# Masked softmax of the attention tiles: mask added by TensorE, bias and extremum in one VectorE operation, normalisation by diagonals in the transposes

## The edit

Queries, the bias table and the masks change sign, so that the logits are stored negated. TensorE adds the mask to the logits in PSUM with a product of the identity and the mask. One VectorE operation adds the bias, writes the logits and finds their minimum. ScalarE's exponential reads them with scale -1. VectorE only inverts the sum; ScalarE scales the identity by the inverse, and the transposing product with that diagonal also normalises. ScalarE copies the gate rows of the norm instead of VectorE. The load of x moves from the projection's fourth chunk to the first query chunk, and the plan of the beats is changed.

```diff
-    c["causal"] = np.where(np.arange(P)[None] <= np.arange(P)[:, None], 0, NEG)
+    c["causal"] = np.where(np.arange(P)[None] <= np.arange(P)[:, None], 0, -NEG)
...
+    t_sel, t_inv, t_dg, u_gc = (sem(k) for k in ("t_sel", "t_inv", "t_dg", "u_gc"))
+    inv_diag = lambda n: rel[:, n % 2, 0:P]
...
-    for t, b in ((1, 19), (2, 56), (3, 106)):
+    for t, b in ((1, 19), (2, 58), (3, 108)):
...
-        put(b2, 1.2 if t == 1 else 0.75, *att(t))
-        b3 = b2 + (6 if t == 1 else 9)
+        put(b2, 2 if t == 1 else 1, *att(t))
+        b3 = b2 + (4 if t == 1 else 7)
...
-        put(b5 + 1, 1.5 if t == 1 else 1.25 if t == 2 else 1, *qs)
-        b6 = b5 + (13 if t == 1 else 16 if t == 2 else 19)
+        put(b5 + 1, 1.3 if t == 1 else 1, *qs)
+        b6 = b5 + (15 if t == 1 else 19)
...
-        put((61, 116, 168, 249)[t], 1.5, *[("fload", t, j) for j in range(3)])
+        put((61, 118, 168, 249)[t], 1.5, *[("fload", t, j) for j in range(3)])
...
                 elif kind == "y" and k == 3:
                     sp.wait_ge(t_ga, t + 1)
                     mixed(gbt[:, :, :], 1, t, z_tl)
                     sp.wait_ge(t_merge, 2 * (t + 1))
+                elif kind == "query" and k == 0:
                     vectors(t)
...
             def logits(n):
+                    pe.wait_ge(t_sel, t + 1)
                 if n >= 2:
                     pe.wait_ge(t_add, n - 1)
-                nc.tensor.matmul(bank(n % 2, widths[t]), qbt[:, h, :], kTp[:, h // GQ, 0:widths[t]], start=True, stop=True).then_inc(t_lg, 1)
+                nc.tensor.matmul(bank(n % 2, widths[t]), qbt[:, h, :], kTp[:, h // GQ, 0:widths[t]], start=True, stop=False)
+                nc.tensor.matmul(bank(n % 2, widths[t]), ident[:, :], selp[:, 0:widths[t]], start=False, stop=True).then_inc(t_lg, 1)
             def flip(n):
-                pe.wait_ge(t_norm, n + 1)
+                pe.wait_ge(t_dg, n + 1)
...
-                    last = nc.tensor.transpose(bank(2 + n % 2, P, P, P * s), pw[:, n % 4, P * s:P * s + P], ident[:, :])
+                    last = nc.tensor.matmul(bank(2 + n % 2, P, P, P * s), pw[:, n % 4, P * s:P * s + P], inv_diag(n), start=True, stop=True)
...
             def exponent(n):
-                act.wait_ge(t_max, n + 1)
+                act.wait_ge(t_add, n + 1)
...
+            def inverse(n):
+                act.wait_ge(t_inv, n + 1)
+                if n >= 2:
+                    act.wait_ge(t_tr, n - 1)
+                nc.scalar.activation(inv_diag(n), ident[:, :], ACT.Copy, scale=mx[:, n % 4, 3:4]).then_inc(t_dg, 1)
...
                 elif kind == "att":
+                    if 1 <= k <= 4:
+                        inverse(H * t + 2 * k - 2)
+                        inverse(H * t + 2 * k - 1)
                     if k < 4:
                         exponent(H * t + 2 * k)
                         exponent(H * t + 2 * k + 1)
...
+                elif kind == "norm" and k == 0:
+                    r = rowsof(t)
+                    act.wait_ge(u_bc, 5 * t + 1)
+                    nc.scalar.activation(h2[0:r, :], SPAN(2, 0, D, r), ACT.Copy).then_inc(u_gc, 1)
...
-            def normalise(n):
-                t = n // H
+            def invert_sum(n):
                 dve.wait_ge(t_exp, n + 1)
-                p = pw[:, n % 4, 0:widths[t]]
-                c.step(nc.vector.reciprocal(mx[:, n % 4, 3:4], mx[:, n % 4, 2:3]))
-                c.step(nc.vector.tensor_scalar(p, p, mx[:, n % 4, 3:4], None, ALU.mult), t_norm)
+                c.step(nc.vector.reciprocal(mx[:, n % 4, 3:4], mx[:, n % 4, 2:3]), t_inv)
             def add_bias(n):
...
-                c.step(nc.vector.tensor_tensor(l, bank(n % 2, w), bt[:, h, SEQ - w:SEQ], ALU.add), t_add)
-                c.step(nc.vector.tensor_tensor(l, l, selp[:, 0:w], ALU.add))
-                c.step(nc.vector.tensor_reduce(mx[:, n % 4, 1:2], l, AX.X, ALU.max, negate=True), t_max)
+                if n >= 2:
+                    dve.wait_ge(t_exp, n - 1)
+                c.step(nc.vector.tensor_tensor_reduce(out=l, in0=bank(n % 2, w), in1=bt[:, h, SEQ - w:SEQ], scale=1.0, scalar=-MARK,
+                                                      op0=ALU.add, op1=ALU.min, accum_out=mx[:, n % 4, 1:2]), t_add)
...
                     dve.wait_ge(w_use, use_at[("y", t, KD - 1)] + 1)
-                    dve.wait_ge(u_bc, 5 * t + 1)
-                    c.step(nc.vector.tensor_copy(h2[0:r, :], SPAN(2, 0, D, r)))
+                    dve.wait_ge(u_gc, t + 1)
```

More of the change, by code:

```diff
@@ L312, in _ @@
             dve.wait_ge(m_t5ps, 1)
-            c.step(nc.vector.tensor_copy(t5row[:, 0:512], bank(6, 512, H)), m_t5row)
-            c.step(nc.vector.tensor_copy(t5row[:, 512:640], bank(7, 128, H)), m_t5row)
+            c.step(nc.vector.tensor_scalar(t5row[:, 0:512], bank(6, 512, H), -1.0, None, ALU.mult), m_t5row)
+            c.step(nc.vector.tensor_scalar(t5row[:, 512:640], bank(7, 128, H), -1.0, None, ALU.mult), m_t5row)
             c.step(nc.vector.memset(eps6[:, :], 1e-6))
@@ L527, in _ @@
                     nc.vector.tensor_scalar(qb0[:, 4 * half:4 * half + 4, :], bank(2 * (u % SLOTS)).rearrange("p (h t) -> p h t", t=P),
-                                            float(P) ** -0.5, None, ALU.mult).then_inc(free, 1)
+                                            -float(P) ** -0.5, None, ALU.mult).then_inc(free, 1)
                 elif kind == "qi":
@@ L869, in queries @@
                 sc = float(P) ** -0.5
-                nc.scalar.activation(main, bank(late_bank(d), 3 * P).rearrange("p (t w) -> p t w", w=P), ACT.Copy, scale=sc).then_inc(l_ev, 1)
+                nc.scalar.activation(main, bank(late_bank(d), 3 * P).rearrange("p (t w) -> p t w", w=P), ACT.Copy, scale=-sc).then_inc(l_ev, 1)
                 at = 6 * P + ST * i
@@ L1892, in exponent @@
                 t = n // H
-                act.wait_ge(t_max, n + 1)
+                act.wait_ge(t_add, n + 1)
                 if n >= 4:
                     act.wait_ge(t_tr, n - 3)
-                nc.scalar.activation(pw[:, n % 4, 0:widths[t]], lg[:, n % 2, 0:widths[t]], ACT.Exp, bias=mx[:, n % 4, 1:2],
+                nc.scalar.activation(pw[:, n % 4, 0:widths[t]], lg[:, n % 2, 0:widths[t]], ACT.Exp, scale=-1.0, bias=mx[:, n % 4, 1:2],
                                      accum_out=mx[:, n % 4, 2:3]).then_inc(t_exp, 1)
+            def inverse(n):
[3 more added lines that the diff above has]
+                nc.scalar.activation(inv_diag(n), ident[:, :], ACT.Copy, scale=mx[:, n % 4, 3:4]).then_inc(t_dg, 1)
             def flipped(n):
@@ L2120, in index @@
                     diag = lg[:, 0, P * t:P * t + P]
-                    c.step(nc.vector.tensor_tensor(diag, diag, causal[:, :], ALU.add))
+                    c.step(nc.vector.tensor_tensor(diag, diag, causal[:, :], ALU.subtract))
             def norm(t, k):
@@ L2280, in step @@
                     dve.wait_ge(z_in, 16 * 5)
-                    c.step(nc.vector.tensor_copy(selp[:, 0:P], causal[:, :]))
+                    c.step(nc.vector.tensor_copy(selp[:, 0:P], causal[:, :]), t_sel)
                 elif kind == "sel":
-                    c.step(nc.vector.tensor_scalar(selp[:, 0:widths[t]], lg[:, 0, 0:widths[t]], MARK, NEG, ALU.not_equal, ALU.mult))
+                    c.step(nc.vector.tensor_scalar(selp[:, 0:widths[t]], lg[:, 0, 0:widths[t]], MARK, -NEG, ALU.not_equal, ALU.mult), t_sel)
                 elif kind == "lmul" or kind == "late" and k not in first_beat and k % 2 == 1 and is_raw(k // 2):
@@ L2294, in step @@
                     if 1 <= k <= 4:
-                        normalise(H * t + 2 * k - 2)
-                        normalise(H * t + 2 * k - 1)
+                        invert_sum(H * t + 2 * k - 2)
+                        invert_sum(H * t + 2 * k - 1)
                     if k < 4:
```

## What the kernel has to compute

```python
score = jnp.where((key_pos[None, :] <= pb[:, None])[None], score, -jnp.inf)
vals, idx = lax.top_k(score, k_sel)
kg, vg = gather_kv(idx)
logits = jnp.einsum('btgrd,btkgd->btgrk', qg, kg) * B_HEAD_DIM ** -0.5
bias = t5_table[t5_bucket(rel)]
logits = jnp.where(valid, logits + bias, -jnp.inf)
p = jax.nn.softmax(logits, axis=-1)
o = jnp.einsum('btgrk,btkgd->btgrd', p, vg)
...
merged = sigmoid(gate_a) * o_A + sigmoid(gate_b) * o_B
x = layer_norm(ALPHA * x + g1 * (merged @ w_out))
h2 = x * (1 + sc2) + sh2
x = layer_norm(ALPHA * x + g2 * PEER(h2))   # 8 heads, each picks 16 of 16384 experts per token:
# out = sum_e softmax(top)_e * gelu(u_e . h2) * v_e, with rows u_e and v_e gathered
```

## The kernel as it stood

| what | value |
|---|---|
| median of three runs | 2448.88 us (2444.82 to 2448.97) |
| the profiled execution | 2447.48 us, span 2445.7 us |
| busy: PE, DVE, ACT, POOL | 1745.2, 1456.4, 674.6, 611.6 us |
| DMA over the span | 798.82 MB, mean 327 GB/s |
| expert dot products (L2076), 544 of 128x1024 | 1225 ns each, from 599.3 to 2429.0 us |
| DVE idle before them, waiting for gathers (prompt rows) | 275.4 us |
| POOL idle before gathers (L1550), waiting for value products (L1584) | 1108.3 us |
| gate copies (L2130), four of 128x1024 | 1224 ns each |

### Profiler output for the unedited kernel

How to read it: one execution, slowest core, us unless ns; L and a number is a source line. 1 busy time by engine, 2 the same in 40 slices (tenths; PEclk the granted TensorE clock), 3 DMA queues, 4 the chain that set the end, 5 groups by cost and what they waited for, 6 DMA issues and landing times. The chain is left out here.

```text
span 2445.7 us, 26920 instructions
## 1 busy us (share of the span) xinstructions
PE 1745.2 (71%) x8567; PEld 987.1 (40%) x8567; DVE 1456.4 (60%) x2987; ACT 674.6 (28%) x2064; POOL 611.6 (25%) x577
## 2 busy tenths in 40 slices
PE   5999999588999467575687546476354657879655
PEld 2878535366464235332445313234010214637211
DVE  1000115348765658989389888479837996353664
ACT  1010003212656433335143325222221113121231
POOL 0000001001223232223333224243433233332341
PEclk8999999679989688657878659678565676575567
DMA  9257618558988899779999788999999999999797
GB/s 326 107 184 265 211 34 245 161 179 292 403 324 343 307 419 391 303 297 379 416 421 387 292 345 321 368 422 421 374 327 422 398 382 405 395 419 365 312 418 285
DMA packets 207246, 798.82 MB, mean 327 GB/s; under 512 B 24185, under 2 KB 88537, under 8 KB 134146
## 3 DMA queue, kind: packets, MB, share of 16 engines
q0 software_dynamic: 81408, 589.61, 60.2%
q1 hardware_dynamic: 115922, 187.06, 21.9%
q10 hardware_dynamic: 9776, 20.43, 2.7%
HBM read 770.48 MB, written 28.63 MB: 327 GB/s over the span
## 5 line engine op out<-in xcount | busy, mean ns | idle before, releaser
L1550 POOL DMA_INDIRECT uv<-in_peer_uv,eidr x512 | 552.5, 1079 | 1406.4 <-PE PS L1584 1108.3
L2076 DVE CUSTOM_DVE_ANT_0 uv<-uv,h2r 128x1024 f32<-128x1024 f32 x544 | 666.7, 1225 | 350.4 <-DMA uv<-in_peer_uv,eidr 275.4
L1584 PE MATMUL PS<-uv,dg 128*32 128x512 f32 x2176 | 467.5, 842 | 438.3 <-ACT dg L1889 416.8
L1584 PEld LDWEIGHTS PS<-uv,dg 128*32 128x32 f32 x2176 | 87.0, 126 | 669.0 <-ACT dg L1889 568.0
L1877 ACT ACTIVATE acts<-dots 128x2 f32<-128x2 f32 x272 | 55.1, 203 | 969.6 <-DVE dots L2076 966.9
L1716 PEld LDWEIGHTS PS<-h2T,wr 128*128 128x128 f32 x1280 | 197.4, 244 | 63.6 <-issue 43.5
L1716 PE MATMUL PS<-h2T,wr 128*128 128x128 f32 (+1 forms) x1280 | 209.2, 329 | 1.1 <-ACT h2T L2005 1.1
L1633 PE MATMUL PS<-htb,wr 128*128 128x416 f32 x384 | 147.0, 539 | 6.8 <-DMA wr<-in_w_late 6.8
L468 PE MATMUL PS<-hT,wb 128*128 128x272 f32 (+1 forms) x608 | 144.2, 399 | 2.9 <-PEq L136 2.9
L1889 ACT ACTIVATE dg<-fold,wts 128x32 f32<-128x32 f32 x544 | 141.0, 305 | 0.0
L468 PEld LDWEIGHTS PS<-hT,wb 128*128 128x128 f32 (+1 forms) x608 | 115.2, 191 | 34.5 <-issue 9.0
(11 more groups left out here) (383 smaller groups left out, 2178.8 us busy)
## 6 DMA issues: line engine op xcount, KB each, us to landing
wr<-in_w_oq SPq DMA_DIRECT2D x120, 512.0 KB, 9.0
wb<-in_w_in SPq DMA_DIRECT2D x15, 2048.0 KB, 10.2
w_ada_p<-in_w_ada POOLq DMA_DIRECT2D x16, 1024.0 KB, 8.1
wr<-in_w_late SPq DMA_DIRECT2D x24, 512.0 KB, 8.6
w_ada_b<-in_w_ada SPq DMA_DIRECT2D x8, 1024.0 KB, 22.4
h2r<-h_d ACTq DMA_DIRECT2D x32, 256.0 KB, 12.0
uv<-in_peer_uv,eidr POOLq DMA_INDIRECT x512, 11.9
kvr<-in_cache_kt SPq DMA_DIRECT2D x48, 128.0 KB, 10.1
```

The lines of the kernel that those rows point to most:

```text
L1550: nc.gpsimd.indirect_dma_start(out=uv[j % RING][:, :], out_offset=None, in_=table, in_offset=bass.IndirectOffsetOnAxis(ids, 0)).then_inc(e ...
L1584: mm = nc.tensor.matmul(PS[row:row + ST, at:at + 512], dg[:, j % DR, :], uv[j % RING][:, D + 512 * half:D + 512 * half + 512], start=m == ...
L2076: c.step(nc.vector.tensor_tensor_reduce(out=uv[j % RING][:, 0:D], in0=uv[j % RING][:, 0:D], in1=h2r[:, q // HT % 2, g % 2, :], scale=1.0, ...
```

## A guess before measuring

From 600 us, one stream of 544 gathers and dot products, limited in turn by the DMA engines and VectorE. Terms 14 + 8 + 3 + 4 + 1 - 7 + 4 = 27 us less gave 2422 us, range 2396 to 2444.

## On the chip

Change in run time: -0.68%.

The changed kernel takes 2426.32 us (median of 4 runs, 2424.3 to 2431.39) where the kernel before takes 2447.68 us in the same comparison: a ratio of 0.9932, 95% interval 0.9907 to 0.9957. The two medians lie 21 us apart; the ratio of 0.9932 stands for 17 us less, with 11 to 23 us as its interval. The profiled executions took 2447.48 us before and 2424.3 us after.

A forecast was written before the change was run, and what follows sets the result against it.

The forecast's parts named there:

- the VectorE savings in tiles 1 to 3: Later tiles' attention: dropping mask addition, separate maximum and normalising pass saves 8 us (tile 1), 3 (tile 2), 14 (tile 3).
- 7 us for TensorE: Attention, all tiles: a second product per head and full products for transposes cost 7 us in all.
- a saving mostly lost: Tile 2's attention, window at 1125 us: DMA share is 1.02, so only 3 us of the VectorE saving counts.
- Step that was mis-sized: tile 0: Tile 0's attention, ahead of the stream: the cheaper softmax was counted as 4 us saved.
- Plan and load of x: Projections and search steps: x loaded behind the y weights means shorter waits, and search steps are more even; 4 us credited.
- The rival that did not come: Attention heads: longer engine round trip holds TensorE's queue and gathers, 0.8 us on 32 heads; 2462 us; chance of slower 0.08.

## Looking back

### Why the time was right and its account was not

**The main cause.** The change made the kernel 17 to 21 us faster (0.9932 of before, 0.9907 to 0.9957, is 17 us; the medians lie 21 us apart). As far as the intervals can tell, all of that is the arithmetic: put into every tile with the old beat plan and the old place of the load, it takes 0.9932 of before as well (0.9905 to 0.9958). By these times more than half comes from tile 0, ahead of the stream, whose attention, a chain of VectorE, ScalarE and TensorE, went from 18.5 to 13.8 us: with the new softmax and the moved gate copy in tile 0 alone the kernel took 2434.0 us, 0.9956 of before (0.9937 to 0.9975), 11 us less. The other tiles brought about 6 us more. The forecast was 27 us less, 2422 us, within its range of 2396 to 2444, and the direction was right. That the sum came this close is partly luck: 12 us too many for tiles 1 to 3 stand against 7 us too few for tile 0.

**Step that failed most: the VectorE savings in tiles 1 to 3.** They were counted as 8 + 3 + 14 us, less 7 us for TensorE, 18 us net. Measured with the old plan they are about 6 us (0.9956 with tile 0 alone, 0.9932 with all tiles), though VectorE became free by 42 us, as the row durations said. The forecast took single windows of 25 us, where VectorE was nearly full and the DMA share 0.68 to 0.76, as if what is saved there stayed saved. The traces show 5 to 7 us won inside each attention and most of it given back in the 16 to 40 beats behind it. For tile 2 the transfers were the limit over the whole stretch (DMA share 1.00 before, 1.02 after, 13.5 us less VectorE work, 3.1 us shorter); that part of the forecast, a saving mostly lost, was right. For tile 1 the attention got 7.0 us shorter and the sixteen beats behind it 6.3 us longer, at DMA shares of 0.98 and 1.02: what is not transferred during the shorter attention has to be transferred behind it. For tile 3 the attention's first eight beats got 6.1 us shorter and the next eight 4.1 us longer, at DMA shares of 0.85 and 0.87, so there it is not the transfers, and the cause stays open. The wait of TensorE for projection weights that follows is as long with the new arithmetic as without it (27.7 and 27.3 us), because it ends with the store of tile 1's result, which the attention does not move.

**Step that was mis-sized: tile 0.** It was given 4 us because its attention stands ahead of the stream. It brought 11 us (6 to 15) by the times of the kernel with the new softmax in tile 0 alone, and 5 to 8 us by the traces, from the first logits to the first dot product (120.1 us in the kernel before, 112 to 115 us in five kernels with the new softmax in tile 0), for 7.9 us less VectorE work (1456.4 to 1448.5 us). Little overlaps there, so what is taken out of the chain counts nearly in full. The forecast missed a second part: TensorE, with more to do, was granted more clock. The output projection of 128 products behind the attention took 16.7 us before and 14.6 us after. With extra TensorE products alone, and the attention as slow as before at 18.8 us, it took 14.6 us as well, in one execution. The Trainium skill, "TensorE: Matmul & The Clock Gate", section "What's actually happening", says that "the default state is throttled, and activity releases the throttle"; these traces agree, with 0.50 granted over 484 to 492 us before and 1.00 after. By that rule an added product is not only a cost, and the forecast had it only as one. It is no sure gain either: in two of five kernels with the new softmax in tile 0 the clock fell back to 0.50 for 3.4 us as the projection began, and the projection took 16.2 us.

**Plan and load of x: credited 4 us, nothing measured that can be told.** The load moved alone took 0.9974 of before (0.9956 to 0.9992), 6 us less, since it ends a 27.3 us wait of TensorE for weights that queued behind it. On top of the new arithmetic, with the old plan, it took 0.9927 (0.9898 to 0.9956) against 0.9932 without it. With the new plan as well the kernel takes 0.9932. These intervals are some 6 us wide to each side, so 4 us are not ruled out. The new plan needs the new arithmetic: with the old softmax in tiles 1 to 3 the new plan and load took 1.0004 of before (0.9984 to 1.0023), some 10 us more than the old ones did (2443.6 and 2434.0 us), as VectorE was then busy 44.6 of 50.5 us in the packed stretch.

**The rival that did not come.** The forecast's way to a slower kernel was the longer round trip per head holding back TensorE's queue, at 0.8 us on each of 32 heads. (That is 25.6 us, a little less than the 27 us of gain that it was said to exceed.) The traces show the opposite: over all 32 heads TensorE waited 29.9 us for VectorE's normalised rows ahead of the transposes, and in the changed kernel 11.7 us for ScalarE's diagonals. The mask products did cost something: in the last tile they take 8.4 us of TensorE, which is busy 22.5 of 25 us there, and VectorE waits 12.1 us for them where it waited 8.7 us for the logits. What that is worth in time, charged at 7 us, was not measured by itself.

**A caution on reading two profiles.** Of the 23.4 us between the two profiled spans, 1.7 us were there before tile 0's attention began, and 7.3 us came between beats 13 and 14, from a window in which TensorE was granted 0.50 in the profile of before and 1.00 in the changed kernel's and in that of the kernel with only the load moved, which changes nothing up to there (the same sixteen products took 8.4 and 5.8 us, TensorE busy throughout in both). In that window the trace does not follow the rule quoted above: TensorE was busy for all of the 10 us at 0.50. The kernel with extra TensorE products in tile 0, the same as the kernel before in the stream, still drifts by 3.5 us against it between beats 24 and 271, so differences of 3 or 4 us between single profiles mean nothing by themselves. The 5 to 7 us inside the attentions stand on firmer ground: both kernels with the new arithmetic and the old plan show them (7.0, 5.0 and 6.1 us; 5.0, 4.9 and 6.0 us). The kernel before ranged from 2433.16 to 2454.05 us over 27 executions, wide enough for such episodes.

What stays open: what takes back the gain of tile 3's attention at DMA shares of 0.85 and 0.87, and why load and arithmetic do not add up. Neither was tried further.

### What to carry to other kernels

Price a saving in a pipelined stretch over the whole stretch, with the parts behind it in which the other limit holds, and not over the window in which the engine is full; here 42 us of VectorE work in the stream were worth 6 us. The same operations in the serial part ahead of the stream, 7.9 us of VectorE work, were worth 5 to 8 us by the traces and 11 us (6 to 15) by the times, so look there first. A schedule and the durations it was made for belong together: the new plan was neutral with the new softmax and, with its moved load, cost some 10 us with the old one.

### What the runs showed of the hardware

- More TensorE work made TensorE's later work faster: eight extra small products and plain products in place of transposes raised the granted clock (0.50 to 0.61 and 0.79 in two 8 us windows) and cut a following run of 128 products from 16.7 to 14.6 us, in one execution. Five kernels with other added TensorE work there took 14.6 us (three) and 16.2 us (two).
- TensorE was granted 0.50 over 10 us in which it was busy throughout; the same eight products took 1.75 us there and 0.98 us in another profile at 1.00.
- A stretch with transfers at a share of 0.98 to 1.02 takes back what was won in the stretch ahead of it: 7.0 us won, 6.3 us given back over the sixteen beats behind.
- The VectorE operation that adds two tensors and finds the minimum took 692 ns at 128x512, as the addition alone had, plus a read of the accumulator that lasts 80 ns. The separate minimum it replaces was 686 ns.
- Plain products with a diagonal in place of transposes are recorded as twice as many instructions (160 for 80), with 300 ns in place of 360 ns each, 23.7 us busy rather than 19.0 us in all. Both means mix stretches at either granted clock.
- A load queued on one engine's queue behind a wait also holds up all later loads there: 73.2 us of waiting on a stored result became a wait of 27.3 us of TensorE for weights that had nothing to do with it.
